# Residual input fetched into the accumulator's tiles with one addition, and normalized tiles spread over seven products

**Profiler page.** The page is one execution under the profiler, slowest core; times in us unless marked ns, Lnnn a source line. Parts: engine busy times, 40 slices in busy tenths (PEclk is TensorE's granted clock), DMA queues, the critical chain, the costliest instruction groups (busy, mean ns, idle before and its releaser), DMA issues.

```text
span 2097.4 us, 25762 instructions
## 1 busy us (share of the span) xinstructions
PE 1985.4 (95%) x10024; PEld 1645.4 (78%) x10024; DVE 1127.6 (54%) x1180; ACT 731.4 (35%) x1133; POOL 951.1 (45%) x519
## 2 busy tenths in 40 slices
PE   7999999999999999999889998989999999999986
PEld 6888888888777787887668887767888888888866
DVE  5668577400166666249873347888544544421646
ACT  2323224100154555213452224354334334332444
POOL 4243342443254445444465542466555555544433
PEclk9999999999999999999999998999999999999998
DMA  5021120112100000312222111232222222364452
GB/s 185 31 90 50 50 90 30 60 70 77 54 25 27 21 21 21 121 51 81 91 71 71 60 60 50 80 119 93 81 91 73 86 84 91 117 209 136 127 169 97
DMA packets 56538, 168.22 MB, mean 80 GB/s; under 512 B 5888, under 2 KB 12160, under 8 KB 55424
## 3 DMA queue, kind: packets, MB, share of 16 engines
q1 hardware_dynamic: 49648, 142.86, 20.3%
q10 hardware_dynamic: 6800, 24.12, 3.1%
HBM read 142.84 MB, written 24.12 MB: 80 GB/s over the span
## 4 chain that ended last, share of the span: by engine, by line
PE 73%; DVE 15%; ACT 5%; issue 4%; DMA 2%; POOL 1%; DVEq 0%; ACTq 0%; SPq 0%; POOLq 0%
PE unit L649 10%; PE unit L655 10%; PE unit L653 10%; PE unit L1014 4%; PE unit L1016 4%; PE unit L1015 3%; PE aux L1014 3%; PE aux L1016 3%; PE aux L1015 3%; PE aux L849 2%; PE aux L855 2%; PE aux L853 2%; PE unit L1112 1%; PE unit L1113 1%; PE unit L1114 1%
## 5 line engine op out<-in xcount | busy, mean ns | idle before, releaser
L507 POOL TENSOR_TENSOR w_hi<-w_raw,one 128x1024 fp32r<-128x1024 f32 x68 | 135.2, 1988 | 479.7 <-PE unit L649 479.7
L649 PE MATMUL unit<-x_lo,w_hi 128*128 128x512 f32 x768 | 301.3, 392 | 16.8 <-POOL w_lo L521 11.6
L655 PE MATMUL unit<-x_hi,w_lo 128*128 128x512 f32 x768 | 299.6, 390 | 0.0
L653 PE MATMUL unit<-x_hi,w_hi 128*128 128x512 f32 x768 | 299.4, 390 | 0.0
L649 PEld LDWEIGHTS unit<-x_lo,w_hi 128*128 128x128 f32 x768 | 144.6, 188 | 48.9 <-POOL w_lo L521 11.6
L510 POOL TENSOR_TENSOR w_lo<-w_raw,w_hi 128x1024 fp32r<-128x1024 f32 x68 | 176.4, 2594 | 5.3
L655 PEld LDWEIGHTS unit<-x_hi,w_lo 128*128 128x128 f32 x768 | 144.4, 188 | 30.6
L653 PEld LDWEIGHTS unit<-x_hi,w_hi 128*128 128x128 f32 x768 | 144.6, 188 | 29.5
L571 POOL TENSOR_TENSOR w_lo<-w_raw,w_hi 128x1024 fp32r<-128x1024 f32 x46 | 113.6, 2469 | 115.1 <-ACT w_hi L1338 115.1
L589 POOL TENSOR_TENSOR beta<-beta,stick 128x128 f32<-128x128 f32 (+7 forms) x64 | 77.2, 1207 | 150.5 <-DVE stick L1861 150.5
L1861 DVE TENSOR_TENSOR_SCAN stick<-stick 128x128 f32<-128x128 f32 (+7 forms) x64 | 106.2, 1661 | 49.8 <-ACT stick L1268 49.8
(11 more groups left out here) (530 smaller groups left out, 5496.4 us busy)
## 6 DMA issues: line engine op xcount, KB each, us to landing
w_raw<-stream SPq DMA_DIRECT2D x157, 512.0 KB, 3.7
w_next<-stream SPq DMA_DIRECT2D x34, 512.0 KB, 4.2
hidden_store<-hidden SPq DMA_DIRECT2D x22, 512.0 KB, 2.6
h_raw<-hidden_store SPq DMA_DIRECT2D x44, 256.0 KB, 3.9
rope_sb<-rope ACTq DMA_DIRECT2D x8, 1024.0 KB, 6.7
w_next<-stream SPq DMA_DIRECT2D x12, 384.0 KB, 3.4
acc<-xT ACTq DMA_DIRECT2D x8, 512.0 KB, 10.2
ret_branch<-acc ACTq DMA_DIRECT2D x8, 512.0 KB, 2.6
```

What stands on the lines that cost most here:

```text
L507: pool.tensor_tensor(w_hi[s][:, 0:width], w_raw[:, s, 0:width], one[:].to_broadcast([P, width]), ALU.mult).then_inc(w_hi_done, 1)
L649: x = pe.matmul(out, w_hi[s][:, wk], lo[:, k, cols], start=first, stop=False, skip_group_check=True)
L653: pe.matmul(out, w_hi[s][:, wk], hi[:, k, cols], start=False, stop=False, skip_group_check=True)
L655: last = pe.matmul(out, w_lo[s][:, wk], hi[:, k, cols], start=False, stop=(k == kts - 1), skip_group_check=True)
```

**Timings so far.**

- median of 3 runs: 2100.11 us
- profiled execution, its time: 2099.48 us
- profiled execution, its span: 2097.4 us
- TensorE matmul (PE) busy: 1985.4 us, 95%
- VectorE (DVE) busy: 1127.6 us, 54%
- GpSimd (POOL) busy: 951.1 us, 45%
- ScalarE (ACT) busy: 731.4 us, 35%
- granted TensorE clock, mean: 0.984

**Computes.**

```python
def layer_norm(x, g, b):
    mu = jnp.mean(x, -1, keepdims=True)
    var = jnp.mean(jnp.square(x - mu), -1, keepdims=True)
    return ((x - mu) * lax.rsqrt(var + LN_EPS)) * g + b

mix = (gates[:, :, 0] * y_sb + gates[:, :, 1] * y_ret) @ w_mix_o[l]
x = layer_norm(DN_ALPHA * x + mix, ln1_g[l], ln1_b[l])        # first residual stage
xa = memory_cross_attention(x, mem, w_mem_q[l], w_mem_kv[l], w_mem_o[l])   # ends in "@ w_mem_o"
x = layer_norm(DN_ALPHA * x + xa, ln2_g[l], ln2_b[l])         # second residual stage
ff = (jax.nn.silu(f[..., :FFN_HIDDEN]) * f[..., FFN_HIDDEN:]) @ w_ffn_out[l]    # f = x @ w_ffn_in
x = layer_norm(DN_ALPHA * x + ff, ln3_g[l], ln3_b[l])
```

**Modification.** The input of a residual sum is fetched from memory (for the first stage from `xT`, for the second from `mid_x`) into the tiles of `acc` that the split of the product's input has freed, in four transfers per stage issued by ScalarE, and `residual` does one operation instead of two. For this the first normalization's tiles are stored to `mid_x`, the first half by ScalarE, the second by SyncE, and a slot of `ln_t` is written again only when its store has landed. ScalarE's square waits for that one operation. The tiles beside the products stand as one, one, one, two, one, one, one beside products 9 to 15, where they were one, two, two, two, one beside products 9 to 13; the loops of ScalarE and GpSimd get an end for the last ones.

```diff
-TILES_BESIDE = {9: (0,), 10: (1, 2), 11: (3, 4), 12: (5, 6), 13: (7,)}
+TILES_BESIDE = {9: (0,), 10: (1,), 11: (2,), 12: (3, 4), 13: (5,), 14: (6,), 15: (7,)}
...
 sync:
+            stream(stream8, SRC_MEM, CH_MEM, KT, 8 * P)
+            for q in range(KT, 2 * KT):
+                sp.wait_ge(n1.affine, q + 1)
+                sp.dma_start(mid_x[q - KT][:, half(1)], ln_t[:, q % 4, :]).then_inc(ln_stored[q % 4], 16)
...
 gpsimd, beside_residual, behind its loop over q:
+                for q in (2 * KT - 2, 2 * KT - 1):
+                    for k in TILES_BESIDE[q]:
+                        tile_lo(k)
...
 scalar:
+            def reload(m, hf, j):
+                ks, use = slice(4 * j, 4 * j + 4), 2 * (m is n2) + hf
+                source = xT.rearrange("(a p) t -> p a t", p=P)[:, ks, half(hf)] if m is n1 else \
+                    mid_x[ks, :, half(hf)].rearrange("k p n -> p k n")
+                act.wait_ge(m.a_split, hf * KT + 4 * (j + 1))
+                if use:
+                    act.wait_ge(x_back[j], 16 * use)
+                act.dma_start(acc[:, ks, half(hf)], source).then_inc(x_back[j], 16)
 def square_of(m, q):
-                act.wait_ge(m.summed, q + 1)
+                act.wait_ge(unit_drained[q % 2], (U_MIX if m is n1 else U_MO) // 2 + q // 2 + 1)
 beside_residual:
+                    if q == 1:
+                        reload(m, 0, 1)
...
+                    if q in (4, 6):
+                        reload(m, 1, q // 2 - 2)
 normed_tile:
+                if hf == 0:
+                    act.dma_start(mid_x[k][:, half(0)], ln_t[:, q % 4, :]).then_inc(ln_stored[q % 4], 16)
...
             single_hi(CH_MEM + 1)
             square_of(n1, 2 * KT - 1)
             total_hi_parts(n1, 1)
+            for k in TILES_BESIDE[2 * KT - 1]:
+                normed_tile(k)
...
             form_hi_part(3)
             square_of(n2, 2 * KT - 1)
             total_hi_parts(n2, 1)
+            for k in TILES_BESIDE[2 * KT - 1]:
+                normed_part(k)
...
 vector, residual:
+                dve.wait_ge(x_back[n // 4], 16 * (2 * (m is n2) + hf + 1))
                 dve.wait_ge(unit_ready, first + q + 1)
-                dve.scalar_tensor_tensor(out=r, in0=f32(x_hi[:, n, half(hf)]), scalar=ALPHA, in1=residual_bank(q),
+                dve.scalar_tensor_tensor(out=r, in0=r, scalar=ALPHA, in1=residual_bank(q),
                                          op0=ALU.mult, op1=ALU.add).then_inc(unit_drained[q % 2], 1)
-                dve.scalar_tensor_tensor(out=r, in0=f32(x_lo[:, n, half(hf)]), scalar=ALPHA, in1=r, op0=ALU.mult,
-                                         op1=ALU.add).then_inc(m.summed, 1)
 center:
                 if q >= 4:
                     dve.wait_ge(freed, q - 3)
+                    if m is n1:
+                        dve.wait_ge(ln_stored[q % 4], 16 * (q // 4))
```

More of the change, by code:

```diff
@@ L274, in layer_program @@
         sbo_hi_done, sbo_split, branch_summed = sem("sbo_hi_done"), sem("sbo_split"), sem("branch_summed")
+        x_back = [sem(f"x_back{j}") for j in range(2)]
+        ln_stored = [sem(f"ln_stored{j}") for j in range(4)]
         mem_loaded, mem_hi_done, mem_split = sem("mem_loaded"), sem("mem_hi_done"), sem("mem_split")
@@ L424, in _ @@
             stream(stream8, SRC_MIX, CH_MIX + KT, KT, 8 * P)
-            stream(stream8, SRC_MEM, CH_MEM, SRC_FFN - SRC_MEM, 8 * P)
+            stream(stream8, SRC_MEM, CH_MEM, KT, 8 * P)
+            for q in range(KT, 2 * KT):
+                sp.wait_ge(n1.affine, q + 1)
+                sp.dma_start(mid_x[q - KT][:, half(1)], ln_t[:, q % 4, :]).then_inc(ln_stored[q % 4], 16)
+            stream(stream8, SRC_MEM + KT, CH_MEM + KT, SRC_FFN - SRC_MEM - KT, 8 * P)
             stream(stream8, SRC_MO, CH_MO + KT, KT, 8 * P)
@@ L1126, in _ @@
                     if hf and k == 0:
-                        pe.wait_ge(n2.summed, 2 * KT + o + 1)
+                        pe.wait_ge(n2.summed, o + 1)
                     x = out_product(out_bank(o), slice(0, HALF), r, slice(o * P, (o + 1) * P), r, k)
@@ L1142, in _ @@
                             if s == 2 and k == 0:
-                                pe.wait_ge(n2.summed, 2 * KT + KT + j + 1)
+                                pe.wait_ge(n2.summed, KT + j + 1)
                             w0 = (k - ks[0]) * QUARTER + j * P
@@ L1392, in _ @@
                 split_a(n1, 0, k)
+            reload(n1, 0, 0)
             for k in range(KT):
@@ L1490, in _ @@
             mem_head(MEM_HEADS - 1, False)
+            for j in range(4):
+                act.wait_ge(ln_stored[j], 64)
+            reload(n2, 0, 0)
             act.wait_ge(unit_drained[1], U_MO // 2)
@@ L1636, in y_square @@
             def y_square(j, o, cols):
-                act.wait_ge(n2.summed, 2 * KT + j + 1)
+                act.wait_ge(n2.summed, j + 1)
                 act.wait_ge(unit_ready, U_FFN + PRODUCTS + KT)
@@ L1936, in residual @@
                 r = acc[:, n, half(hf)]
+                dve.wait_ge(x_back[n // 4], 16 * (2 * (m is n2) + hf + 1))
                 dve.wait_ge(unit_ready, first + q + 1)
-                dve.scalar_tensor_tensor(out=r, in0=f32(x_hi[:, n, half(hf)]), scalar=ALPHA, in1=residual_bank(q),
+                dve.scalar_tensor_tensor(out=r, in0=r, scalar=ALPHA, in1=residual_bank(q),
                                          op0=ALU.mult, op1=ALU.add).then_inc(unit_drained[q % 2], 1)
-                dve.wait_ge(unit_drained[q % 2], first // 2 + q // 2 + 1)
-                dve.scalar_tensor_tensor(out=r, in0=f32(x_lo[:, n, half(hf)]), scalar=ALPHA, in1=r, op0=ALU.mult,
-                                         op1=ALU.add).then_inc(m.summed, 1)
                 if n == 0:
                     return
-                dve.wait_ge(m.summed, q + 1)
+                dve.wait_ge(unit_drained[q % 2], first // 2 + q // 2 + 1)
+                if n == 1:
+                    dve.wait_ge(unit_drained[0], first // 2 + q // 2 + 1)
                 if n > 1:
@@ L2228, in y_add @@
                 n = cols.stop - cols.start
-                dve.wait_ge(n2.summed, 2 * KT + j + 1)
+                dve.wait_ge(n2.summed, j + 1)
                 if o > 1:
```

**Effect.** Slower: a run takes 0.51% more time than it did.

| | before | after |
|---|---|---|
| median of 5 executions each | 2100.11 us (2097.86 to 2101.08) | 2111.03 us (2107.18 to 2111.07) |
| ratio, 95% interval | | 1.0051 [1.0039, 1.0063] |
| profiled execution, its time and span | 2099.48, 2097.4 us | 2109.59, 2107.7 us |
| VectorE busy | 1127.6 us | 1092.3 us |

What follows compares the result with a forecast made beforehand. The prediction took TensorE (95% busy) to bound the kernel. It summed 10 us gained, 17 to 18 lost and 1 us back at the starts to about 6 us slower: 2106 us, range 2096 to 2114.

Steps and rivals of the forecast that it cites:

- The term of the gain: Second half of both residual stages: lighter VectorE/ScalarE loop brings the last product's weights some 5 us earlier each, about 10 us gained.
- The term of the loss: Behind each stage's last product: GpSimd's low part of tile 7 ahead of the next weights, about 9 us lost per stage.
- slack in the forecast: Second residual stage: TensorE's wait for the second normalization, said to leave only 4.7 us of slack.
- the 1 us counted back at the starts of the stages: At the starts: 1 us said to come back, set against the loss.
- a little more: First stage: new stores that hold the ring of four tiles, a little on top of about 9 us lost; no separate size.
- The case against: Lighter loop removes nearly all weight waits, late tile 7 hides under the second normalization's slack: near 2092 us; faster 0.18.

**Why the prediction was right.**

**The main cause.** 2106 us was forecast, and the kernel took 2111.03 us. It was forecast that the kernel ends slower, because the last tile of the first half, now made behind the last product, stands on GpSimd ahead of the weights that TensorE needs next. That is what happened, and it is the main cause: with GpSimd's low part of tile 7 put behind those weights and nothing else altered, the kernel took 2100.75 us, 9.0 of the 10.7 us by the ratios. The spread of the tiles alone, with no transfer added, made the kernel before 12.6 us slower (2111.28 us); the one addition alone left it at 2097.16 us.

**The term of the gain was too small.** The prediction had the last product's weights some 5 us earlier in each stage, 10 in all, for the addition and the spread together. In the traces each stage's last product ended 6.5 and 9.5 us earlier than before, counted from the stage's first matmul. With the one addition alone it ended 2.2 and 3.5 us earlier, with the spread alone 5.4 and 5.1. The loop between VectorE and ScalarE in the first stage shows which half did it. Where pairs of tiles followed each other, two residual sums lay up to 9.75 us apart before (1036.37 to 1046.12) and up to 9.70 us with the one addition alone (1023.58 to 1033.28). Where one tile stood, they lay 7.2 us apart, with one addition (1023.47 to 1030.65 after) and with two (1019.79 to 1026.98 with the spread alone); at the one pair left, 7.9 us (1030.65 to 1038.51 after). It was the pairs in succession that made the loop long, and hardly the second addition.

**The term of the loss was too small by about as much.** It was put at about 9 us per stage. Against products that ended 6.5 and 9.5 us earlier, the follow-up ended 8.0 and 3.0 us later: 14.5 and 12.5 us lost. The earlier end became a longer wait. In the second stage TensorE stood 13.0 us for the weights behind tile 7, where it had stood 1.8. In the first stage it waited 7.0 us for the memory's low part, where it had waited 3.7, because that part still follows tile 6 through VectorE and ScalarE, and then 4.8 us for the weights behind tile 7. The 4.7 us that TensorE had waited for the second normalization of the second stage, counted as slack in the forecast, hid nothing: the second half's sums, and the normalization with them, came 2.9 us later themselves, and the wait was still 4.4 us. That the two errors cancel is in part luck, and in part not: as long as the follow-up hangs on tile 7, an earlier end of the products only lengthens the wait. Of the 1 us counted back at the starts of the stages no run shows a separate worth.

**The stores were named as a little more; they are about 4 us.** They were seen as holding the ring of four tiles, without their place in SyncE's order. Issued by ScalarE instead, they gave 4.2 us back in the change and 4.0 us in the kernel with one addition alone; each figure is just clear of the noise, and the two agree. In the first stage the last low part of the normalization came 4.1 us earlier for it (148.2 us after the stage's first matmul, not 152.3). Net, 9 less 5, the forecast had 4 us lost per stage. Measured were 8.0 and 3.0, and 3.9 in place of 8.0 with these stores issued by ScalarE. So this is the term of the sum that was mis-sized where it matters, and most of what the forecast of 6 us slower falls short of the 10.7.

**The case against, a time near 2092 us by the lighter loop, did not come.** The waits for weights inside the second stage fell only from 9.7 to 6.1 us, and the late tile 7 did not hide. The kernel with one addition, the tiles as before and the stores on ScalarE came nearest, at 2094.01 us: the addition was of use in the end, while the spread lost behind the products what it gained beside them.

**What to carry to other kernels.**

Work that is spread out to relieve a loop comes to its end later, and its last piece then stands in some engine's order ahead of whatever the next stage needs first: look at that engine's order behind the loop, not only at the loop. An earlier end of a stage is worth nothing unless the first instruction of the next stage can start earlier too. A store that frees a buffer does not belong behind loads that wait for something else; put it on an engine that is done at that time.

**What the runs showed of the hardware.**

TensorE's granted clock fell at its long waits. Stretches after (us from the start; length, busy time and count of PE, PEld, DVE, ACT and POOL, granted clock, DMA share, GB/s):

```profile
1068.00:1076.00 8.00, 7.62 (x44) 7.43 (x45) 1.64 (x3) 3.24 (x5) 2.69 (x2) 0.70 0.41 131
1397.00:1403.00 6.00, 6.00 (x19) 4.81 (x20) 0.00 (x0) 2.19 (x4) 6.00 (x6) 0.71 0.05 21
```

Behind the waits of 4.8 and 13.0 us the granted clock was 0.70 and 0.71 of full speed, a mix of its two levels, 1.2 and 2.4 GHz; inside the wait of 13.0 us it was 0.50 (1390 to 1397 us). The same stretches of the kernel before had 1.00 (their span shifted by 2 to 10 us). The chain shows pieces of 0.43 us for one matmul at 1398 us, where the last matmuls ahead of the wait began 0.23 us apart. The kernel before had low stretches too, but elsewhere: 0.95 over its second stage's products, 1290 to 1385 us, where the kernel after had 1.00. Behind the first stage the loss is plain, before and then after:

```profile
1060.00:1110.00 50.00, 43.91 (x255) 38.52 (x256) 31.06 (x31) 24.36 (x32) 33.30 (x18) 0.97 0.23 73
1060.00:1110.00 50.00, 39.37 (x187) 32.42 (x186) 26.05 (x27) 22.87 (x32) 26.73 (x16) 0.84 0.30 100
```

With tile 7's low part behind the weights the same stretch had 0.98. So a part of what that order costs may go through the clock; it was not separated from the waits. Over the whole span the mean clock was 0.981 against 0.984, and single executions of the kernel before had 0.980 to 0.986, so the sum of it is not shown.

The store of 256 KB landed in 2.0 us as a median, and the first one took about 6 us, from issue at 1087.39 to VectorE's release at 1093.40, with a 512 KB load issued just ahead of it on SyncE. The Trainium skill, in "DMA: Bandwidth & Descriptors", section "Issuing engines are not separate DMA queues", says that transfers issued by several engines run on the same DMA engines, and that issuing them from several saves only the time on the sequencer. Here it was worth 4.2 us: ScalarE could issue each store as its tile was made, where SyncE stood behind loads that waited for GpSimd. How much of it was SyncE's late issue (2.5 us, from 1084.9 to 1087.39) and how much the load ahead of the store was not separated.
